# Token shift moved into the attention stage; RWKV preparation and output normalisation pipelined over head pairs

### What does this kernel compute?

```python
def centred_token_shift(p, mu):
    pad = jnp.pad(p, ((0, 0), (1, 1), (0, 0)))
    nb = 0.5 * (pad[:, :-2] + pad[:, 2:])
    return p + mu.astype(p.dtype) * (nb - p)
...
    w_log = -jax.nn.softplus(-(f(w0)[:, None, None, :]
                               + jnp.einsum('blr,drc->dblc', jnp.tanh(w_lo), f(w_up)))) - 0.5
    decay = jnp.exp(-jnp.exp(w_log))
    a = jax.nn.sigmoid(f(a0)[:, None, None, :] + jnp.einsum('blr,drc->dblc', a_lo, f(a_up)))
    g = jax.nn.sigmoid(g_lo) @ f(g_up)
    kk = hd(k * f(k_k))
    kk = kk / jnp.maximum(jnp.sqrt(jnp.sum(kk * kk, axis=-1, keepdims=True)), 1e-12)
    k_dir = hd(k[None] * (1.0 + (a - 1.0) * f(k_a)))
...
    mean = jnp.mean(y, axis=-1, keepdims=True)
    var = jnp.mean(jnp.square(y - mean), axis=-1, keepdims=True)
    y = ((y - mean) * lax.rsqrt(var + RWKV_GN_EPS)).reshape(Bsz, L, C) * f(lnx_g) + f(lnx_b)
    bonus = (jnp.sum(rh[None] * k_dir * f(r_k), axis=-1, keepdims=True) * vh[None]).sum(axis=0)
    return ((y + bonus.reshape(Bsz, L, C)) * g).astype(out_dtype)
```

### Which lines change?

The shift phase is gone. In the attention phase, ScalarE follows the second half of each RWKV tile's drain with `rest = (1 - mu) * raw`, and VectorE, between attention tiles, does `near = left + right` and `near * mu/2 + rest`; `raw` is a ring of 3, and the tiles come in another order. The preparation is unrolled over the pairs, TensorE and ScalarE work ahead of VectorE, and the logarithms of the decay are no longer scaled or subtracted: the backward scan runs with a negative stride, and the exponential "before" a token is the one "after" its neighbour, read one column off, with GpSimd mending the chunk edges. Squares of all pairs are summed into 16 rows of 264 columns (head by half of the tokens), where one square root and one reciprocal serve all pairs; a matmul spreads them back. The output phase does the same: a centring matrix subtracts the mean in the matmul that adds the two directions, and the gain and bias are folded into `gate` and `bonus` beforehand. `N_HALVES` is 16. The diff, cut; most removed lines are those of the functions shown above.

```diff
+                def shift(j):
+                    part = RW_ORDER[j]
+                    dst = rk[:, part] if part < 8 else v_pad[:, part - 8, 0:N_TOK] if part < 12 else low[:, part - 12]
+                    dve.wait_ge(s["drained"], 1 + 2 * j + 2)
+                    if j >= 2:
+                        dve.wait_ge(s["shifted"], 1 + j - 1)
+                    v.tensor_tensor(near[:, j % 2], raw[:, j % 3, 0:N_TOK], raw[:, j % 3, 2:N_TOK + 2], ALU.add)\
+                     .then_inc(s["neared"], 1)
+                    dve.wait_ge(s["neared"], 1 + j + 1)
+                    dve.wait_ge(s["kept"], 1 + j + 1)
+                    v.scalar_tensor_tensor(out=dst, in0=near[:, j % 2], scalar=mu[:, 1, part:part + 1],
+                                           in1=rest[:, j % 2], op0=ALU.mult, op1=ALU.add).then_inc(s["shifted"], 1)
...
                         add_bias(n + 1)
+                    while moved < (n_halves * n // T) // 2:
+                        shift(moved)
+                        moved += 1
                     while made < min(6 * n_pairs * (n + 1) // (T - 4), 6 * n_pairs):
                         pairs.make(dve, made // 6, made % 6)
                         made += 1
+                while moved < N_SHIFT:
+                    shift(moved)
+                    moved += 1
...
+                    if h == 1:
+                        if j + 3 < N_SHIFT:
+                            load(j + 3)
+                        if j >= 2:
+                            act.wait_ge(s["shifted"], 1 + j - 1)
+                        act.wait_ge(s["drained"], 1 + half + 1)
+                        act.wait_ge(s["mu_made"], 1 + 1)
+                        nc.scalar.mul(rest[:, j % 2], raw[:, j % 3, 1:N_TOK + 1], mu[:, 2, RW_ORDER[j]:RW_ORDER[j] + 1])\
+                          .then_inc(s["kept"], 1)
...
-def shift_phase(core, raw, rk, v_pad, low):
...
 def rwkv_prepare_phase(core, rk, v_pad, low, seqs, last_decay, gate, bonus):
...
+        restart = ph.sb("restart", [P, 2, N_TOK])
+        sig, a, ak, kd, after, shrink = (ph.sb(n, [P, 2, N_TOK]) for n in ("sig", "a", "ak", "kd", "after", "shrink"))
+        grow = ph.sb("grow", [P, 2, N_TOK + 1])
+        kk, scaled = ph.sb("kk", [P, N_TOK]), ph.sb("scaled", [P, N_TOK])
+        norm = ph.sb("norm", [N_HALVES, HALF])
...
+                def make_gate(i):
+                    if i >= 1:
+                        pe.wait_ge(s["bonus_made"], 1 + i)
+                    for h, cols in halves:
+                        last = nc.tensor.matmul(ps_gate[:, h, 0:HALF], up[:, i, 2, :], low[:, 1, cols], start=True, stop=True)
+                    last.then_inc(s["gate_made"], 1)
+                def spread_norm(i):
+                    if i >= 1:
+                        pe.wait_ge(s["bonus_begun"], 1 + i)
+                    for h, _ in halves:
+                        last = nc.tensor.matmul(ps_sum[:, h, 0:HALF], head_of[:, i, h], norm[:, :], start=True, stop=True)
+                    last.then_inc(s["norm_spread"], 1)
+                def sum_bonus(i):
+                    pe.wait_ge(s["scaled_made"], 1 + i + 1)
+                    for h, cols in halves:
+                        last = nc.tensor.matmul(ps_sum[:, h, 0:HALF], core.ones_head[:, :], scaled[:, cols],
+                                                start=True, stop=True)
+                    last.then_inc(s["bonus_summed"], 1)
...
+                for i in range(N_PAIRS):
+                    if i + 1 < N_PAIRS:
+                        pe.wait_ge(up_loaded[i + 1], 1 + 16)
+                        for d in range(2):
+                            project(i + 1, 0, d)
+                    sum_bonus(i)
+                    if i + 1 < N_PAIRS:
+                        for d in range(2):
+                            project(i + 1, 1, d)
+                        make_gate(i + 1)
+                        spread_norm(i + 1)
             @block.scalar
             def _(act):
...
+                def sigmoid(i, kind, d):
+                    n = 4 * i + 2 * kind + d
+                    act.wait_ge(s["projected"], 1 + n + 1)
+                    if i >= 1:
+                        act.wait_ge(s["ak_made"] if kind else s["logs"], 1 + 2 * (i - 1) + d + 1)
+                    dst = (a if kind else sig)[:, d]
+                    nc.scalar.activation(two(dst), up_to[n % 2][:, :, 0:HALF], ACT.Sigmoid,
+                                         bias=col(i, 2 * kind + d)).then_inc(s["sigmoided"], 1)
+                def widen(i):
+                    act.wait_ge(s["rest_made"], 1 + 1)
                     for d in range(2):
...
+                        act.wait_ge(s["sigmoided"], 1 + 4 * i + 2 + d + 1)
+                        if i >= 1:
+                            act.wait_ge(s["exps_used"], 1 + 2 * (i - 1) + d + 1)
+                        nc.scalar.activation(kd[:, d], a[:, d], ACT.Identity, bias=col(i, 7), scale=col(i, 5))\
+                          .then_inc(s["widened"], 1)
+                def copy_gate(i):
+                    act.wait_ge(s["gate_made"], 1 + i + 1)
+                    nc.scalar.mul(two(gate[:, i]), ps_gate[:, :, 0:HALF], ln[:, i, 0:1]).then_inc(s["gated"], 1)
+                def exponentiate(i):
+                    act.wait_ge(s["edge_set"], 1 + 1)
                     for d in range(2):
                         act.wait_ge(s["logs"], 1 + 2 * i + d + 1)
...
+                        if i >= 1:
+                            act.wait_ge(s["exps_used"], 1 + 2 * (i - 1) + d + 1)
+                            act.wait_ge(s["edges_taken"], 1 + 2 * (i - 1) + d + 1)
+                        nc.scalar.activation(grow[:, d, 1 - d:1 - d + N_TOK], after[:, d], ACT.Exp, scale=LOG_DECAY)
+                        nc.scalar.activation(shrink[:, d], after[:, d], ACT.Exp, scale=-LOG_DECAY).then_inc(s["exped"], 1)
+                nc.scalar.activation(low[0:64, 0], low[0:64, 0], ACT.Tanh).then_inc(s["tanhed"], 1)
+                act.wait_ge(s["vec_loaded"], 1 + 16)
+                act.wait_ge(s["ln_loaded"], 1 + 16)
+                for i in range(N_PAIRS):
+                    if i >= 2:
+                        act.wait_ge(s["squares_summed"], 1 + i - 1)
+                    nc.scalar.activation(square[:, i % 2], k(i), ACT.Square, scale=col(i, 4)).then_inc(s["squared"], 1)
+                act.wait_ge(s["squares_summed"], 1 + N_PAIRS)
+                nc.scalar.activation(norm[:, :], ps_gate[0:N_HALVES, 0, 0:HALF], ACT.Sqrt).then_inc(s["rooted"], 1)
+                for i in range(N_PAIRS):
+                    for kind in range(2):
+                        for d in range(2):
+                            sigmoid(i, kind, d)
+                    if i == 0:
+                        nc.scalar.activation(low[:, 1], low[:, 1], ACT.Sigmoid).then_inc(s["low_made"], 1)
+                    copy_gate(i)
+                    widen(i)
+                    exponentiate(i)
...
+                def make_logs(i):
+                    for d in range(2):
+                        dve.wait_ge(s["sigmoided"], 1 + 4 * i + d + 1)
+                        if i >= 1:
+                            dve.wait_ge(s["exped"], 1 + 2 * (i - 1) + d + 1)
+                        way = slice(None, None, -1 if d else 1)
+                        v.tensor_tensor_scan(after[:, d, way], restart[:, d, way], sig[:, d, way], 0.0, ALU.mult, ALU.add)\
+                         .then_inc(s["logs"], 1)
+                def make_keys(i):
+                    dve.wait_ge(s["norm_spread"], 1 + i + 1)
+                    if i >= 1:
+                        dve.wait_ge(s["fixed"], 1 + i)
+                        dve.wait_ge(s["exps_used"], 1 + 2 * i)
+                    v.scalar_tensor_tensor(out=two(kk[:, :]), in0=two(k(i)), scalar=col(i, 4), in1=ps_sum[:, :, 0:HALF],
+                                           op0=ALU.mult, op1=ALU.mult).then_inc(s["kk_made"], 1)
+                    for d in range(2):
+                        dve.wait_ge(s["widened"], 1 + 2 * i + d + 1)
+                        v.tensor_tensor(kd[:, d], kd[:, d], k(i), ALU.mult).then_inc(s["kd_made"], 1)
+                    dve.wait_ge(s["kk_made"], 1 + i + 1)
+                    for d in range(2):
+                        dve.wait_ge(s["sigmoided"], 1 + 4 * i + 2 + d + 1)
+                        v.tensor_tensor(ak[:, d], a[:, d], kk[:, :], ALU.mult).then_inc(s["ak_made"], 1)
+                    dve.wait_ge(s["kd_made"], 1 + 2 * i + 2)
+                    if i >= 1:
+                        dve.wait_ge(s["bonus_summed"], 1 + i)
+                    v.tensor_tensor(scaled[:, :], kd[:, 0], kd[:, 1], ALU.add).then_inc(s["both_made"], 1)
+                    dve.wait_ge(s["both_made"], 1 + i + 1)
+                    v.scalar_tensor_tensor(out=scaled[:, :], in0=scaled[:, :], scalar=col(i, 6), in1=r(i),
+                                           op0=ALU.mult, op1=ALU.mult).then_inc(s["scaled_made"], 1)
+                def make_sequences(i):
+                    dve.wait_ge(s["ak_made"], 1 + 2 * i + 2)
```

(142 more changed lines are left out.)

233 lines of the change are left out of this document (78 added, 155 removed).

### What did one profiled run look like?

How to read it: one execution, slowest core, us unless ns; L and a number is a source line. 1 busy time by engine, 2 the same in 40 slices (tenths; PEclk the granted TensorE clock), 3 DMA queues, 4 the chain that set the end, 5 groups by cost and what they waited for, 6 DMA issues and landing times. The chain is left out here.

```text
span 2586.5 us, 40694 instructions
## 1 busy us (share of the span) xinstructions
PE 1867.0 (72%) x16364; PEld 1204.1 (47%) x16364; DVE 913.6 (35%) x1738; ACT 403.8 (16%) x918; POOL 196.8 (8%) x242
## 2 busy tenths in 40 slices
PE   4939993219999475588887886467975888778872
PEld 3617772119999354433333332355864333333331
DVE  5816665764334443211111111685122111111114
ACT  1114442322222111100000000232111000000000
POOL 0100002004433000000000000100000000000001
PEclk8969996659999687689999888698985899999885
DMA  2283330000000032599999997373216799999972
GB/s 101 70 215 119 123 107 15 3 4 10 4 4 4 1 134 79 219 376 422 422 422 422 422 422 296 103 268 110 73 40 242 323 422 423 423 422 422 422 323 100
DMA packets 122596, 551.75 MB, mean 213 GB/s; under 512 B 11008, under 2 KB 33408, under 8 KB 105312
## 3 DMA queue, kind: packets, MB, share of 16 engines
q1 hardware_dynamic: 107360, 495.07, 48.3%
q10 hardware_dynamic: 7776, 28.32, 2.9%
q0 software_dynamic: 7328, 26.48, 2.8%
HBM read 496.52 MB, written 52.53 MB: 212 GB/s over the span
## 5 line engine op out<-in xcount | busy, mean ns | idle before, releaser
L1722 PE MATMUL exp_ps_up<-moe_ring,exp_x 128*64 128x512 f32 x2048 | 512.0, 657 | 109.2 <-issue 105.4
L1722 PEld LDWEIGHTS exp_ps_up<-moe_ring,exp_x 128*64 128x64 f32 x2048 | 179.7, 150 | 413.8 <-issue 413.7
L1752 PE MATMUL exp_ps_y<-moe_ring,exp_hidden_t 128*64 128x512 f32 x1024 | 240.9, 625 | 48.6 <-DMA moe_ring<-in_moe_w 43.9
L1681 ACT ACT_TABLE_LOAD x32 | 41.1, 1283 | 992.5 <-PE exp_ps_up L1722 992.5
L1752 PEld LDWEIGHTS exp_ps_y<-moe_ring,exp_hidden_t 128*64 128x64 f32 x1024 | 88.0, 143 | 181.6 <-issue 181.6
L1600 DVE TENSOR_TENSOR exp_hidden<-exp_ps_up,exp_hidden 128x512 f32<-128x512 f32 x32 | 22.1, 692 | 295.6 <-PE exp_ps_up L1722 295.6
L1609 DVE COPY exp_y_rows<-exp_ps_y 128x512 f32<-128x512 f32 x64 | 41.2, 685 | 232.5 <-PE exp_ps_y L1752 232.5
L233 PE MATMUL glu_acc<-hn,glu_ring 128*128 128x264 f32 x512 | 116.5, 392 | 8.2 <-DMA glu_ring<-in_w_glu 8.2
L1653 POOL DMA_INDIRECT exp_x_rows<-token_rows,exp_index x34 | 32.2, 946 | 1112.9 <-DVE exp_index L1584 1112.9
L233 PEld LDWEIGHTS glu_acc<-hn,glu_ring 128*128 128x128 f32 x512 | 98.8, 193 | 25.7 <-issue 8.4
L1584 DVE CAST exp_index<-exp_ps_more 128x1 uint32<-128x1 f32 x34 | 5.4, 158 | 296.0 <-PE exp_ps_more L1699 296.0
(11 more groups left out here) (404 smaller groups left out, 2979.3 us busy)
## 6 DMA issues: line engine op xcount, KB each, us to landing
moe_ring<-in_moe_w SPq DMA_DIRECT2D x192, 2048.0 KB, 19.9
expert_rows<-exp_y_rows ACTq DMA_DIRECT2D x32, 512.0 KB, 10.1
s_g_t<-s_g_rows SPq DMA_DIRECT2D x16, 512.0 KB, 7.1
s_f<-s_f_rows SPq DMA_DIRECT2D x16, 512.0 KB, 6.3
glu_ring<-in_w_glu SPq DMA_DIRECT2D x16, 512.0 KB, 3.6
att_ring<-in_w_rw ACTq DMA_DIRECT2D x14, 512.0 KB, 3.8
s_turns<-s_turn_rows SPq DMA_DIRECT2D x16, 396.0 KB, 6.5
s_f_rows<-att_f SPq DMA_DIRECT2D x24, 256.0 KB, 2.1
```

The lines of the kernel that those rows point to most:

```text
L1681: nc.scalar.activation(hidden[:, :], ps_1[0:2 * CAP, :], ACT.Silu).then_inc(s["silued"], 1)
L1722: last = nc.tensor.matmul(ps_up[j][mine, :], x[:, k, mine], ring[:, u, j, 512 * k:512 * (k + 1)], start=(k == 0), stop=(k == SLOTS - 1))
L1752: last = nc.tensor.matmul(ps_y[h][mine, :], hidden_t[:, f, mine], ring[:, u, 2, at:at + 512], start=(f == 0), stop=(f == FF_TILES - 1))
```

### How long did it take before?

| | before |
|---|---|
| time, median of 3 runs | 2587.31 us (2583.88 to 2588.8) |
| the profiled execution | 2588.24 us, its span 2586.5 us |
| mean granted TensorE clock | 0.85 |
| busy share: PE, DVE, ACT, POOL | 72%, 35%, 16%, 8% |
| attention phase, about 160 to 404 us | PE busy 218.82 us, DVE 136.15 us |
| token shift, 404 to 438.5 us | no PE, DVE 30.77 us |
| preparation, 438.5 to 577.5 us | DVE 94.09 us, ACT 45.52 us, PE 33.24 us |
| recurrence, 577.5 to 854 us | PE 262.92 us |
| output normalisation, 854 to 914 us | DVE 31.34 us, PE 17.02 us, ACT 7.93 us |

### What was expected?

Three phases between barriers were taken as bound by VectorE and waits between engines; 34.5 + 56 + 26 - 3 = 113.5 us saved gave 2474 us, 8 times in 10 between 2456 and 2494 us.

### Did it help?

Run time went down by 4.6%.

| | before | after |
|---|---|---|
| time, median | 2586.16 us (4 runs) | 2466.11 us (4 runs, 2461.85 to 2470.55) |
| ratio, 95% interval | 1 | 0.9536 (0.9516 to 0.9556) |
| profiled execution, span | 2588.24, 2586.5 us | 2470.55, 2468.8 us |

A forecast was written before the change was run, and what follows sets the result against it.

The forecast's parts named there:

- the four terms: Whole kernel: shift phase 34.5 us, preparation 56 us and output 26 us saved, less 3 us charged in the attention phase.
- The shift inside the attention phase for about 3 us: Attention phase: 14 tiles, some 20 us of VectorE passes, cost 3 us for delayed tiles and the last tile's shift.
- The strongest counter-case: Attention phase: tile normalisation waits for shift passes and ScalarE's drain, stretching the kernel to about 2600 us; chance of slower 0.02.
- The preparation down to 83 us, VectorE bound at about 15.7 us a pair: Preparation: 14.7 us VectorE plus 1 us waits a pair, four pairs 63, head 15, barriers 5; 56 us saved.
- The output phase down to 34 us: Output normalisation: wide matmuls, root, short reciprocal, spreading, passes and the phase's start total 34 us; 26 us saved.
- the wide matmuls: Output phase: 24 matmuls, each two partly overlapping records of 0.69 us at the low clock, 14 to 25 us.
- The tail of root, reciprocal, spreading and 8 passes: Output phase: root, short reciprocal and spreading add 6 us, two passes per pair 7 us.
- Nothing given back behind: Behind the three phases: nothing was loaded ahead under their cover (DMA share 0 to 0.02), so no loss.
- the short reciprocal: Preparation head and output phase: half a reciprocal of 3.45 us in the head; within 6 us with root and spreading in output.

### Why was the prediction right, and where a term was off?

The prediction took three phases that stand between barriers, priced what was left of each, and summed. The median came out at 2466 us, 8 us below the 2474 us forecast. The main cause is as it said: the token shift's phase (36.1 us with its barrier) is gone, the preparation went from 139.9 to 83.7 us, and the output normalisation from 60.9 to 28.6 us, from the first instruction of a phase to the first of the next. That is 124.5 us, of which 4.6 us went into a longer attention phase (2.6 us) and a longer barrier behind it (2.0 us). So the four terms came to 119.9 us where 113.5 us had been forecast: 36.1 for the shift's phase (34.5 forecast, without its barrier), 56.2 for the preparation (56), 32.2 for the output normalisation (26), and 4.6 given back in the attention phase (3). The rest of the kernel moved by 2.2 us the other way, and the profiled spans differ by 117.7 us, the medians by 120 us.

**The shift inside the attention phase for about 3 us: right for the phase (2.6 us), and 2.0 us of barrier come on top.** With the shift alone moved, and preparation and output as before, the kernel took 2550.37 us, 0.9872 of the kernel before beside it, which is 33 us less. VectorE's 14 pairs of passes (0.70 and 0.77 us) lie in its idle time beside a busy TensorE. Of the 2.6 us, 0.8 us are paid at the end: the last copy of the attention phase comes that much later behind the last drain, because ScalarE's pass for the shift stands between them. The rest comes a little at a time before. From the last instruction of the attention phase to the first of the next it took 1.4 us before, where the next phase (the shift's) has 5 semaphores, and 3.4 us after, where the next one (the preparation) has 38. The strongest counter-case, that attention tiles would wait for the shift, did not come: TensorE waited 9.9 us for normalised tiles before and 11.2 us after, 9.4 and 9.0 us of it in one wait each. The waits of TensorE, after and then before:

```profile
PE att_tp L441 <- DVE att_probs L524: 11.2, 5, 9.0
```

```profile
PE att_tp L445 <- DVE att_probs L528: 9.9, 2, 9.4
```

**The preparation down to 83 us, VectorE bound at about 15.7 us a pair: right.** It took 83.7 us: 14.5 us up to the first pair's scans (15 forecast), 64.5 us for the four pairs (63), 4.7 us for the barrier (5). A later pair took 15.31 us. Within it two sizes were off and met: VectorE's own part was 13.35 us, not 14.7, because passes in a row overlap (0.62 us from start to start, where each is recorded with 0.70 us), and the wait was 1.96 us, not 1. ScalarE and TensorE were said to be ahead of VectorE; TensorE was not at that place: its matmuls for the gate and for the spreading start only behind VectorE's last pass over the pair before, and take 4.2 us at a granted clock of 0.54, while VectorE has 2.4 us of scans to do. The first pair took 3.2 us more than the others, since its wait for the matmuls that spread the norm was 5.12 us. That the sum fits to 1 us is in part luck.

What made up the saving is now measured in part. Holding the next pair's projections back until VectorE was through with the pair before cost 20.0 us. Giving back the full-width root and reciprocal, 13 us of VectorE's work, cost 0.3 us. With both given back the phase was still 35.6 us shorter than before: VectorE's work was 25 us less (69.11 against 94.09 us; copies, squares, scalings and subtractions are gone, and a second pass for the bonus came in), and the remaining 10.6 us are less idle time.

By VectorE's waits in the two traces, the root is not what shortened the idle time, though it stood in each pair's chain before. With both given back, the 28.7 us of waits for the root (23.4 us) and for the first load are replaced by 33.8 us of waits for sigmoids, widened keys, loads and the first root. What is gone without a substitute are the 8.6 us in which VectorE waited for the exponentials, of which ScalarE had one buffer before and has one for each direction now, and 4.4 us of short waits of VectorE for its own results. ScalarE also loads 9 function tables in that phase instead of 12, 1.28 us each. None of these was run by itself, so this share of the saving is read from the traces and not shown by an experiment.

**The output phase down to 34 us: right in kind, too large by 5.4 us.** The term that was off is the wide matmuls (128 by 264, two records each), put at 14 to 25 us by the clock and summed near the middle. They took 14.6 us from the first to the last (766.1 to 780.7 us). The first 8 took 6.79 us, mostly at the lower level of 1.2 GHz; then, with TensorE busy throughout, the granted clock rose to the full 2.4 GHz and groups of 4 took 2.05 us. Two stretches of the kernel after show it, and two of the same phase before, at the low clock all along, where 4 matmuls took 4.25 us and TensorE was idle for the other 9.75 of 14 us (start and end, length, busy us of PE, PEld, DVE, ACT, POOL with instructions, granted clock, DMA share, GB/s):

```profile
766.00:773.00 7.00, 6.87 (x17) 5.12 (x18) 0.79 (x3) 0.65 (x2) 0.00 (x0) 0.56 0.06 19
773.00:781.00 8.00, 7.75 (x32) 4.06 (x30) 2.12 (x3) 1.96 (x4) 0.00 (x0) 1.00 0.00 0
```

```profile
856.00:870.00 14.00, 4.25 (x8) 2.35 (x8) 7.78 (x7) 1.98 (x2) 0.00 (x0) 0.50 0.00 0
870.00:884.00 14.00, 4.25 (x8) 2.35 (x8) 7.59 (x8) 1.98 (x2) 0.00 (x0) 0.50 0.00 0
```

So the clock was the high one for the later two thirds of the matmuls, and it came with the pipelining: the same phase put back as a chain of pairs was at 0.50 again and took 59.7 us, while with the pipelining kept and root and reciprocal at full width the phase was at 0.73 in the mean. The tail of root, reciprocal, spreading and 8 passes took 11.3 us where 13 were allowed. With root and reciprocal at full width the phase took 31.6 us, so the 16 rows gave 3.0 us of the 32.2 us; gain and bias folded in ahead gave at most 1.2 us; overlap with the higher clock, and the mean taken off inside the matmul, gave the rest. These last were not separated.

**Nothing given back behind: right, as far as the scatter lets it be seen.** The part behind the output phase took 1671.4 us before and 1674.4 us after; in six other kernels that share it, with other changes before it, it took 1667.4 to 1673.3 us. The 3.0 us are half of that spread, though the highest value is the one of the kernel after, so a small loss there is neither shown nor excluded.

The prediction priced the short reciprocal (half of 3.45 us where the kernel before had 3.45 us a pair; it measured 1.79 us) as a saving within its sums and did not ask whether it was on the path. In the preparation it hardly was: the full-width one cost 0.3 us.

### What carries over to other kernels?

Where phases are separated by barriers, price each phase by its busiest engine plus the waits that the new order leaves: here 113.5 us were forecast so and 120 us came, and moving the shift alone, or undoing the output phase alone, each gave its own term. Do not count an engine's saved work as saved time until you have looked for the wait that takes its place: 13 us less of floors and reciprocals in the preparation were worth 0.3 us, because VectorE then waited for the matmuls that spread the result, and ahead of the first pair it had to wait for the other engines anyway. Elementwise work that fills a whole phase is nearly free in the idle time of a neighbour phase that another engine bounds, as the token shift was: 36.1 us of phase for 2.6 us of attention and 2.0 us of a barrier that has more semaphores behind it.

### What did the runs show of the hardware?

The shift's phase was itself slowed by its division between two engines. In the kernel before, the second pass of VectorE over a tile took 1.67 us for the tiles where GpSimd added neighbours at the same time, and 0.77 us for the last two, where GpSimd was through:

```profile
433.15 1.67 DVE L652 SCALAR_TENSOR_TENSOR v_pad<-shift_off,shift_mu,raw 128x528 f32<-128x528 f32 x1
433.19 1.06 POOL L639 TENSOR_TENSOR shift_near<-raw 128x528 f32<-128x528 f32 x1 [1.26 <-DVE shift_off L648]
434.75 0.69 DVE L648 SCALAR_TENSOR_TENSOR shift_off<-shift_near,raw 128x528 f32<-128x528 f32 x1
435.48 0.77 DVE L652 SCALAR_TENSOR_TENSOR low<-shift_off,shift_mu,raw 128x528 f32<-128x528 f32 x1
```

The 0.90 us between them, 12 times, are 11 us. Each long pass ends 0.57 us behind the end of GpSimd's, which took 1.06 us with and without VectorE beside it. The very first pass of VectorE in the phase, which met GpSimd half way (1.11 us instead of 0.70 us), also ends 0.56 us behind GpSimd's end. In the attention phase, where VectorE adds the neighbours itself, the last pass of a tile, with two inputs as here, took 0.77 us each time. The Trainium skill, page "SBUF — State Buffer", section "SBUF: two separate sides", says that a VectorE instruction with two SBUF inputs and a GpSimd instruction that reads SBUF share a port pair under an exclusive lock, held for a whole instruction, by the one that starts first. The trace agrees in that one of the two is held up until the other is through: VectorE's pass is longer by 0.90 us, GpSimd's is not. The records start VectorE's pass 0.04 us ahead of GpSimd's, so they do not show that the first one gets the ports.

A reciprocal on VectorE took 3.45 us on 128 by 528, 1.79 us on 16 by 264 and 0.55 us on 128 by 64, and on a single column 0.16 us with 128 partitions and 0.15 us with 16. So its time goes by columns, and 112 idle partitions save nothing. Folding 4 pairs into 16 rows saves VectorE's time because it cuts the columns from 4 times 528 to 264.
